# Where the modulation's row chunks run: scan and norms only, two sections moved, one weight split placed earlier

## What was changed

Rows chunks of the list are no longer taken in a feed-forward (`sums_step`), only in the scan, and what is left of them right behind the scan's last step. Section 3 of `mod_2` goes from the sums to the rows in norms, which with that have 36 chunks in place of 32. The counts become places: norms 1 to 4 keep five chunks, norm 5 has three in place of five, norm 6 three as before, norm 7 two later ones, norm 8 four in place of two (one at the first `post_norm` pair), norm 9 four in place of none. In `norm`, behind the group's products, up to two more chunks are prepared before the gates are added.

```diff
     def norm_product(self):
-        if not self.norm_left:
+        if not self.places or not self.places.pop(0):
             return
-        self.norm_left -= 1
...
+    def sums_step(self):
+        if self.side and self.side[0][0] == "sums":
+            self.side_step()
+        else:
+            self.move_sections()
...
     def h_rstd(self, n):
-        self.norm_left = self.norm_counts.pop(0) if self.norm_counts else 0
+        self.places = list(self.norm_places.pop(0)) if self.norm_places else []
...
         while next(products, "ended") != "ended":      # norm
             self.norm_turn()
+        self.split_ahead = 2
+        self.prepare_ahead(len(self.asked) - 1)
+        self.split_ahead = 4
         while self.to_turn:
             self.norm_turn()
...
-        self.side_step()                               # ffn, hidden (inward and outward)
+        self.sums_step()
...
-        self.by_sums("mod_2", 1, 1, mod_2, ("b_mod", 0), [3, 4], 1, (4,), ())
+        self.by_sums("mod_2", 1, 1, mod_2, ("b_mod", 0), [4], 1, (4,), ())
...
-        self.by_norms(13, 1, mod_2, ("b_mod", 0), [0, 2, 5], (), ())
-        self.norm_counts = [5, 5, 5, 5, 5, 3, 2, 2]
+        self.by_norms(13, 1, mod_2, ("b_mod", 0), [0, 2, 3, 5], (), ())
+        self.norm_places = [(1, 1, 1, 1, 1)] * 4 + [(0, 1, 1, 1), (1, 1, 1), (0, 0, 1, 1), (1, 1, 1, 1), (1, 1, 1, 1)]
...
         self.interleave([item(d, step) for step in range(TT) for d in range(2)], 2, 1, beside)   # mlstm
+        while self.side and self.side[0][0] == "rows":
+            self.side_step()
+        self.end_rows()
...
         for pair in range(KD // 2):                    # post_norm
             self.norm_turn()
+            self.norm_product()
```

More of the change, by code:

```diff
@@ L209, in __init__ @@
         self.rows_open = None
-        self.norm_rows, self.norm_counts, self.norm_left, self.to_turn = [], [], 0, []
+        self.norm_rows, self.norm_places, self.places, self.to_turn = [], [], [], []
         self.squares = []
@@ L702, in inward @@
             else:
-                self.side_step()
+                self.sums_step()
             gated(j, found)
@@ L2919 @@
             (a["ada_w"][0], (0, 1, 7, 8)), (a["ada_w"][1], (0, 1, 2, 3)), (a["ada_w"][0], (5,)), (a["ada_w"][1], (4, 5, 6, 8)),
-            (a["w_mod_2"][0], (0, 2, 5))) for i in sections]),
+            (a["w_mod_2"][0], (0, 2, 3, 5))) for i in sections]),
         "ada_sums": section_chunks(np.concatenate([w[:, i * D:(i + 1) * D] for w, sections in (
             (a["ada_w"][0], (2, 3, 4, 6)), (a["ada_w"][1], (7,))) for i in sections], axis=1)),
-        "mod_2": section_chunks(np.concatenate([a["w_mod_2"][0][:, i * D:(i + 1) * D] for i in (1, 3, 4)], axis=1)),
+        "mod_2": section_chunks(np.concatenate([a["w_mod_2"][0][:, i * D:(i + 1) * D] for i in (1, 4)], axis=1)),
         "ffn_in": np.concatenate([inward_chunks(w) for w in a["ffn_w_in"].reshape(4, D, 2 * F)]),
```

## The computation

```python
def _modulation(s, w, b):
    m = s @ w + b                      # s: 1 x 1024, w: 1024 x (9 * 1024)
    return m.reshape(s.shape[0], N_MOD, 1, D_MODEL)

def _modulate(h, shift, scale):
    return _rms_norm(h) * (1.0 + scale) + shift
...
h = h + 0.5 * mod[:, 2] * _swiglu(_modulate(h, mod[:, 0], mod[:, 1]), ffn_w_in[layer, 0], ffn_w_out[layer, 0])
nx = _modulate(h, mod[:, 3], mod[:, 4])
...
h = h + mod[:, 5] * yx
h = h + 0.5 * mod[:, 8] * _swiglu(_modulate(h, mod[:, 6], mod[:, 7]), ffn_w_in[layer, 1], ffn_w_out[layer, 1])
```

## The kernel as it stood

| what | value |
|---|---|
| time, median of 3 runs | 2517.52 us (2516.51 to 2520.52) |
| the profiled execution: its time, its span | 2515.44 us, 2513.4 us |
| TensorE busy | 2387.4 us (95%) |
| VectorE, ScalarE, GpSimd busy | 1168.8, 966.6, 702.2 us |
| chain that ended last | TensorE 76%, VectorE 13%, DMA 4%, ScalarE 4% |
| VectorE passes of the sums (`acc`) | 182 of 1135 ns |
| TensorE idle until VectorE wrote `w_lo` | 4.7 us in 2 waits, longest 3.4 us |
| TensorE idle until GpSimd wrote `w_lo` | 8.5 us in 7 waits, longest 2.7 us |
| TensorE idle until a chunk of `ada_rows` landed | 6.4 us in 4 waits, longest 4.9 us |

### One profiled run, no edit

How to read it: one execution, slowest core, us unless ns; L and a number is a source line. 1 busy time by engine, 2 the same in 40 slices (tenths; PEclk the granted TensorE clock), 3 DMA queues, 4 the chain that set the end, 5 groups by cost and what they waited for, 6 DMA issues and landing times.

```text
span 2513.4 us, 34374 instructions
## 1 busy us (share of the span) xinstructions
PE 2387.4 (95%) x14410; PEld 1975.9 (79%) x14410; DVE 1168.8 (47%) x1945; ACT 966.6 (38%) x1492; POOL 702.2 (28%) x205
## 2 busy tenths in 40 slices
PE   7999999999889999999999999889999997998998
PEld 4878877887668788877888878479987865677997
DVE  4876623345656825113111116825544556723665
ACT  4221233344333222224222224744445554654543
POOL 0444342001102444443434344020004463233000
PEclk9999999999999999999999999999999999998999
DMA  7353535324344444234232235054553201113452
GB/s 299 134 186 124 201 120 224 108 94 156 116 146 163 158 159 181 90 107 168 80 112 102 69 124 193 1 185 161 196 200 136 78 27 52 60 68 128 166 197 88
DMA packets 53258, 336.55 MB, mean 134 GB/s; under 512 B 5744, under 2 KB 7792, under 8 KB 21104
## 3 DMA queue, kind: packets, MB, share of 16 engines
q1 hardware_dynamic: 53104, 334.35, 37.1%
HBM read 333.28 MB, written 1.05 MB: 133 GB/s over the span
## 4 chain that ended last, share of the span: by engine, by line
PE 76%; DVE 13%; DMA 4%; ACT 4%; issue 3%; POOL 1%; SPq 0%; DVEq 0%; ACTq 0%
PE bank L1680 75%; DVE acc L2225 3%; DMA raw<-ffn_in 2%; PE bank L1689 1%; DVE temp L2225 1%; DMA raw<-ada_rows 1%; DVE column L2519 1%; DVE a_lo L2300 1%; ACT w_hi L2026 1%; DVE temp L2506 1%; DMA first<-ada_rows 0%; POOL w_lo L2683 0%; DVE l_q L2510 0%; DVE s_y L2225 0%; DVE acc L2248 0%
## 5 line engine op out<-in xcount | busy, mean ns | idle before, releaser
L2683 POOL TENSOR_TENSOR w_lo<-raw,w_hi 128x2048 fp32r<-128x2048 f32 (+4 forms) x161 | 648.3, 4030 | 1567.3 <-ACT w_hi L2026 1567.3
L1680 PE MATMUL bank<-n_hi,w_hi 128*128 128x512 f32 (+1 forms) x2312 | 813.3, 352 | 21.9 <-POOL w_lo L2683 8.5
L1680 PE MATMUL bank<-n_lo,w_hi 128*128 128x512 f32 (+1 forms) x2312 | 805.4, 348 | 0.0
L1680 PE MATMUL bank<-n_hi,w_lo 128*128 128x512 f32 (+1 forms) x2312 | 805.0, 348 | 0.0
L2026 ACT ACTIVATE w_hi<-raw 128x2048 fp32r<-128x2048 f32 (+3 forms) x251 | 419.4, 1674 | 427.4 <-PE bank L1680 276.6
L1680 PEld LDWEIGHTS bank<-n_hi,w_hi 128*128 128x128 f32 x2312 | 442.5, 191 | 92.5 <-issue 17.9
L1680 PEld LDWEIGHTS bank<-n_hi,w_lo 128*128 128x128 f32 x2312 | 442.4, 191 | 54.8
L1680 PEld LDWEIGHTS bank<-n_lo,w_hi 128*128 128x128 f32 x2312 | 442.7, 191 | 52.3
L1680 PE MATMUL bank<-a_hi,w_hi 128*128 128x512 f32 (+1 forms) x880 | 306.8, 349 | 0.0
L1680 PE MATMUL bank<-a_hi,w_lo 128*128 128x512 f32 (+1 forms) x880 | 305.1, 347 | 0.0
L1680 PE MATMUL bank<-a_lo,w_hi 128*128 128x512 f32 (+1 forms) x880 | 305.0, 347 | 0.0
(11 more groups left out here) (347 smaller groups left out, 2476.4 us busy)
## 6 DMA issues: line engine op xcount, KB each, us to landing
raw<-ffn_in SPq DMA_DIRECT2D x88, 1024.0 KB, 6.9
raw<-ada_rows SPq DMA_DIRECT2D x58, 1024.0 KB, 4.9
raw<-ffn_out SPq DMA_DIRECT2D x32, 768.0 KB, 4.3
raw<-up SPq DMA_DIRECT2D x22, 1024.0 KB, 4.7
raw<-ada_sums SPq DMA_DIRECT2D x20, 1024.0 KB, 5.0
raw<-ffn_out SPq DMA_DIRECT2D x32, 640.0 KB, 4.0
raw<-even_in SPq DMA_DIRECT2D x12, 1024.0 KB, 5.5
raw<-mod SPq DMA_DIRECT2D x12, 1024.0 KB, 5.0
```

Of the source, the lines that this page charges most:

```text
L1680: return pe.e.matmul(out, lhs, rhs, start=start, stop=stop, skip_group_check=True)
L2683: tt_(out, raw, hi.bitcast(F32), ALU.subtract).then_inc(*up("w_lo_pool", i))
```

## Timing with the edit

New time over old: 0.9946, so faster.

The changed kernel took 2505.39 us (median of 4 runs, 2503.40 to 2507.38), the kernel before 2519.02 us beside it (2516.51 to 2523.33). The ratio is 0.9946, with a 95% interval of 0.9935 to 0.9958: 13.6 us less, about 11 to 16 by the interval. The profiled execution took 2503.40 us, its span is 2501.4 us.

A forecast was written before the change was run, and what follows sets the result against it. TensorE was taken to bound the feed-forward stretches (316.0 of 320 us busy in the first) but not the scan. The terms -8 + 4 - 1.5 - 2 + 4 - 4 gave -7.5 us, so 2510 us, range 2502 to 2518.

The forecast's parts named there:

- the early split: Last feed-forward: splitting ahead of the gates removes most of TensorE's waits there (3.4 us longest, 4.7 us in two places): -4 us.
- Six chunks out of the first feed-forward: First feed-forward, TensorE-bound: six chunks at 1.07 us plus some 0.3 us each leave it, about -8 us.
- Half of it given back in the scan: Scan's end: TensorE's holes take about half of the six chunks; program order and VectorE operations give 4 us back.
- Norm 5 with two chunks fewer: Norm 5 loses two chunks: -2 us.
- The last two norms: Last two norms get six more chunks, partly hidden by idle time, later splits of the group's chunks included: +4 us.
- the other side: Scan hides none of six chunks (+8 us); last two norms' four chunk loads come late (+10 us): about 2524 us.
- Section 3 of the second block's modulation, from VectorE's sums to the norms: Section 3's four chunks of four passes become rows in norms, saving about 1.5 us of totals and transposes.

## Review

### Why the prediction was right, and where it was wrong

The direction and the range held (2510 us forecast, 2502 to 2518, and 2505.4 measured), but the gain is 13.6 us and not 7.5. Two of the terms were wrong in kind, norm 5 and the early split, and one stage that gained had no term. That the total came within the range is in part luck: 7.9 us more than forecast in norm 5 and 4.5 us in the second feed-forward stand against 9.4 us lost at the end, where the forecast had 4 us lost and 4 us gained.

**The main cause.** Two parts of the change make the gain: the six modulation chunks by rows that leave the first feed-forward for the scan, with the line that closes the last of them behind the scan, and the fifth modulation chunk that leaves norm 5. With only these two in the kernel before it took 2498.7 us beside 2517.4 us, a ratio of 0.9921; the whole change has 0.9946 beside its own kernel before. What is left of the change, the section moved to the norms, one more chunk out of norm 5, the other chunks in norms 8 and 9 and the early split, gives about 5 us of that back (1 to 11 by the intervals).

**Six chunks out of the first feed-forward: 8 us.** Right: the same matmuls come 8.8 us earlier behind that stage. In it TensorE is busy nearly all the time (316 of 320 us), so each chunk's 1.07 us and its transposes count in full.

**Half of it given back in the scan: 4 us.** Not settled. The changed kernel lost 1.8 us there, and the five kernels with these chunks moved lost 0.3 to 3.7 us; but the two kernels that left them in place also differ from before by 0.9 and 3.6 us in this stage. What the trace shows is that the holes took chunks: TensorE had stood for 4.7 and 3.8 us of two ten-us stretches near the scan's end; afterwards it is busy 9.5 and 9.9 us of ten in the 20 us that hold five chunks.

**The second feed-forward: no term at all.** It gained 4.5 us. The step that was missing is that the lines added behind the scan also close the last rows chunk of the scan. Before, that chunk's transposes stood behind a group of products on TensorE, VectorE's next instruction was the one that reads them, and it stood for 11.7 us; the sums of that stage, whose chunks hold raw buffers, ran late, and TensorE waited three times for a low part, 3.5 us, with a mean granted clock of 0.83 in the ten us with the end of the longest. With the closing line alone in the kernel before, this stage came 4.0 us nearer (the whole kernel's ratio, 0.9989 with an interval of 0.9977 to 1.0002, is too wide to show it by itself), and all five kernels with the rows chunks moved have 4.2 to 4.5 us there. While GpSimd makes a low part, VectorE's passes can be slower: one subtraction of 128 x 512 that takes 0.69 us took 3.19 us in the kernel before, from 868.76 us until GpSimd's 4.54 us were over. The Trainium skill (GPSIMD Engine Reference, Key points) has the two engines share SBUF interfaces, with contention for VectorE instructions of two SBUF inputs; the trace agrees with that: this subtraction reads two tiles of SBUF, and one that reads a PSUM bank took 0.69 us at 867.30 us, beside the same work of GpSimd.

**Norm 5 with two chunks fewer: 2 us.** This term was the largest miss of size: 9.9 us. It was costed as TensorE's work, 1 us a chunk (at the forecast's own price of 1.07 and 0.3 us it would have been 2.7 us for two). The figures of the kernel before already had TensorE waiting 6.4 us for chunks of `ada_rows`, 4.9 us the longest, but the waits were never placed. Nearly all of them, 6.1 us, were norm 5's: the fifth chunk needs a raw buffer that the first one must give back, and its load stood 10.5 us in the chain. With that one chunk moved to norm 8 in the kernel before, norm 5 gained 9.2 us: 5.0 us of waits, about 1.4 us of the chunk's own work, and most of the rest is the slow clock behind the gap. Four earlier norms take five chunks as well and wait at most 0.24 us; their load is shorter (6.4 to 8.0 us) and the fifth chunk's place later in the norm.

**The last two norms: 4 us lost.** Right in kind, too small. From the last mixer product to the end the changed kernel lost 9.4 us, although its early split was to gain 4 us there. Part of it is what the prediction named as the other side: chunks that land late, with the splits in front of them. Norm 8's four chunks took all four raw buffers, the two weight chunks of the last feed-forward's first group came late, and norm 9's third chunk was waited for over 5.5 us. Without the early split the loss is 7.7 us; without norm 9's chunks, their section left with the sums, it is 5.2 us. With three chunks in norm 8, none in norm 9 and no early split there is none. How those 5.2 us divide between norm 8's fourth chunk and the early split wasn't measured by itself.

**The early split of weight chunks, ahead of the gates of the last feed-forward's first group: 4 us gained.** Wrong. The changed kernel without it took 2504.3 us, ratio 0.9951 (0.9934 to 0.9968), which can't be told from 0.9946, and its last stage loses no more (7.7 us against 9.4). The wait of 3.4 us was seen rightly, but it is not tied to one chunk: with the fourth chunk's split ahead of the gates, TensorE waits 4.7 us for the fifth chunk, whose low part VectorE makes at 2315.30 us, behind the gates. Here the gates, work of ScalarE and VectorE, stand between the group and the steady run of products, and moving one split ahead of them moved the wait to the next.

**Section 3 of the second block's modulation, from VectorE's sums to the norms: 1.5 us.** The matmuls behind the section's totals in the third feed-forward come 1.7 us earlier in the changed kernel and in the same without the early split, and 0 us in the kernels that left the section with the sums. As a whole the section brought nothing that can be told: left with the sums, and without norm 9's chunks, the kernel has a ratio of 0.9959 (0.9944 to 0.9974).

### What to carry to other kernels

Filling idle places is limited by what they hold: with four raw buffers a fifth chunk in one norm cost 9 us, where its own matmuls are 1.1 us, and in four other norms it cost next to nothing. So compare the time from the buffer's release to the chunk's place with the time of its load beside the other loads, and not only the engine's time. A piece of work left open at the end of a stage is closed in the next one, behind whatever stands there: close it where it ends. And a wait in front of one chunk is a gain only if the chunk behind it isn't the next to wait; ask what comes second before a split is moved forward.

### What was not expected of the hardware

The price of a gap is more than the gap: behind norm 5's two waits of TensorE, 6.1 us, the granted clock had a mean of 0.80 from 1680 to 1690 us, with 71 matmuls where 84 to 86 stand at 1.00. For 6.1 us behind the gap the matmuls stood 0.21 us apart and then 0.12 us, so that time was nearly twice what it would have been: some 2.5 to 3 us more, an estimate from these rows. In norm 9 of the changed kernel the mean clock was 0.57 in the ten us with the wait of 4.5 us for a chunk, in the second feed-forward of the kernel before 0.83 in the ten us with the end of a wait of only 2.7 us.
